# Differential attention with 64-row score matmuls, tiles taken in pairs, and a rearranged output chain

**Profiler page.** How to read it: one execution, slowest core, us unless ns; L and a number is a source line. 1 busy time by engine, 2 the same in 40 slices (tenths; PEclk the granted TensorE clock), 3 DMA queues, 4 the chain that set the end, 5 groups by cost and what they waited for, 6 DMA issues and landing times.

```text
span 1647.9 us, 25747 instructions; the slowest of 8 cores (1633.8 to 1647.9 us)
## 1 busy us (share of the span) xinstructions
PE 1454.3 (88%) x8736; PEld 739.9 (45%) x8736; DVE 781.8 (47%) x1202; ACT 715.7 (43%) x1072; POOL 378.1 (23%) x362
## 2 busy tenths in 40 slices
PE   1899888899897999999828988888998889999997
PEld 1345555544343444444314455555443434444443
DVE  4415655775374224422644166656853732253226
ACT  5336566655352223322362365566454522232223
POOL 0001001124042333333300011001230513333333
PEclk9899999999998999999958999999999989999999
DMA  9421011103312453544230210011031134356442
GB/s 249 58 26 14 1 27 27 27 1 44 56 30 40 76 79 59 87 87 62 45 61 13 27 14 13 16 26 27 1 71 29 30 58 73 69 123 130 77 81 103
DMA packets 43566, 88.05 MB, mean 53 GB/s; under 512 B 2480, under 2 KB 33968, under 8 KB 39344
## 3 DMA queue, kind: packets, MB, share of 16 engines
q0 software_dynamic: 36816, 65.62, 25.0%
q1 hardware_dynamic: 6336, 20.12, 3.5%
q10 hardware_dynamic: 288, 0.66, 0.2%
HBM read 143.62 MB, written 8.39 MB: 92 GB/s over the span
## 4 chain that ended last, share of the span: by engine, by line
PE 68%; DVE 14%; issue 9%; DMA 4%; ACT 3%; POOL 1%; DVEq 1%; SPq 1%; ACTq 0%; POOLq 0%
PE PS L434 19%; PE PS L222 13%; PE PS L444 9%; PE PS L229 7%; PE PS L278 6%; PE PS L329 5%; PE PS L311 5%; DVE OT L870 2%; DMA X<-x 1%; DMA RING<-w_c 1%; DVE XS L678 1%; DVE OS L708 1%; ACT PTB L517 1%; PE PS L458 1%; PE PS L252 1%
## 5 line engine op out<-in xcount | busy, mean ns | idle before, releaser
L434 PE MATMUL PS<-HT,RING 128*128 128x512 bf16 x1536 | 348.5, 384 | 7.8 <-DVE YC L835 4.3
L517 ACT ACTIVATE PTB<-PS 128x1024 bf16<-128x1024 f32 (+1 forms) x320 | 271.6, 894 | 156.4 <-PE PS L311 94.1
L852 DVE TENSOR_TENSOR M<-PS,GT 128x512 f32<-128x512 f32 x192 | 132.5, 691 | 371.7 <-PE PS L444 274.8
L222 PE MATMUL PS<-HT,RING 128*128 128x512 bf16 x1280 | 287.7, 383 | 4.5 <-DVE YA L701 4.2
L600 ACT ACTIVATE GT<-PS,VPP 128x512 bf16<-128x512 f32 x192 | 131.5, 687 | 349.7 <-PE PS L434 349.7
L434 PEld LDWEIGHTS PS<-HT,RING 128*128 128x128 bf16 x1536 | 151.6, 99 | 194.4 <-issue 18.0
L222 PEld LDWEIGHTS PS<-HT,RING 128*128 128x128 bf16 x1280 | 124.9, 99 | 152.6 <-issue 10.9
L329 PE MATMUL PS<-VA,PTB 128*128 128x130 bf16 x2176 | 179.6, 221 | 10.7 <-DVE OS L708 9.8
L311 PE MATMUL PS<-QK 128*128 128x512 bf16 (+3 forms) x640 | 174.4, 349 | 15.6 <-ACT PTB L517 15.4
L329 PEld LDWEIGHTS PS<-VA,PTB 128*128 128x128 bf16 x2176 | 141.8, 98 | 67.2 <-issue 17.5
L970 POOL TENSOR_TENSOR M<-M 128x512 f32<-128x512 f32 x64 | 80.7, 1260 | 283.4 <-DVE M L852 283.4
(11 more groups left out here) (109 smaller groups left out, 1637.9 us busy)
## 6 DMA issues: line engine op xcount, KB each, us to landing
RING<-w_c POOLq DMA_DIRECT2D x32, 1152.0 KB, 9.9
RING<-w_in_p POOLq DMA_DIRECT2D x14, 1024.0 KB, 11.0
X<-x SPq DMA_DIRECT2D x16, 512.0 KB, 13.9
RING<-w_out_p POOLq DMA_DIRECT2D x8, 1024.0 KB, 9.8
y<-X SPq DMA_DIRECT2D x16, 512.0 KB, 2.7
RING<-w_in_p POOLq DMA_DIRECT2D x8, 512.0 KB, 5.7
GREP<-post_g_rep SPq DMA_DIRECT2D x2, 512.0 KB, 4.1
GREP<-pre_g_rep ACTq DMA_DIRECT2D x1, 512.0 KB, 5.5
```

The costliest lines, as they stand in the source:

```text
L222: ins = pe.matmul(out=PS[:, b, :], lhsT=W[:, k, col0:col0 + 128], rhs=HT[:, k, tb * 512:(tb + 1) * 512], start=(k == 0), stop=(k == 7))
L434: ins = pe.matmul(out=PS[:, b, :], lhsT=W[:, (n * 8 + k) * 128:(n * 8 + k + 1) * 128], rhs=HT[:, k, tb * 512:(tb + 1) * 512], start=(k == ...
L517: drain(act.activation(out=M.PTB[:, g % 3, :, c0:512], in_=PS[:, b - 1:b + 1, c0:512], func=AF.Exp, scale=0.125), b)
L852: drain(dve.tensor_tensor(out=(M.M0, M.M1, M.M1)[n][:], in0=PS[:, b, :], in1=M.GT[:, n, :], op=ALU.mult), b)
```

**Timings so far.**

| | before |
|---|---|
| time, slowest core, median of 3 | 1648.08 us |
| span of the profiled execution (core 1, the slowest) | 1647.9 us |
| spans of the 8 cores | 1633.8 to 1647.9 us |
| mean granted TensorE clock, by core | 0.960 to 0.965 |
| TensorE matmul busy | 1454.3 us (88%) |
| VectorE busy | 781.8 us (47%) |
| ScalarE busy | 715.7 us (43%) |
| GpSimd busy | 378.1 us (23%) |
| share of TensorE on the chain that ended last | 68% |

**Task.**

```python
D_MODEL, BATCH, SEQ, DEPTH = 1024, 8, 2048, 2        # one batch element of 2048 x 1024 per core
CHUNK, BRANCH_WIDTH, ATT_HEADS, ATT_QK_DIM, ATT_V_DIM = 64, 512, 4, 64, 128

def diff_attention(q, k, v, lam):
    # q, k: (B, H, 2, S, 64); v: (B, H, S, 128)
    ...
        mask = key_chunk[None, :] <= q_chunk[:, None]
        s = jnp.einsum('bhmqd,bhmkd->bhmqk', qb, k).astype(jnp.float32) * scale
        s = jnp.where(mask, s, -jnp.inf)
        p = jax.nn.softmax(s, axis=-1)
        a = p[:, :, 0] - lam * p[:, :, 1]
        return jnp.einsum('bhqk,bhkd->bhqd', a.astype(v.dtype), v)
    ...

def hybrid_layer(x, layer_idx, ...):
    h = rms_norm(x, pre_g)
    z = h @ w_in
    q, k, v, g_a, p_in, g_b, s_u, s_v, g_c = jnp.split(z, offsets, axis=-1)
    ...
    o = diff_attention(q, k, v, lam)
    o = rms_norm(o, subln_g) * (1.0 - lam_init)
    y_a = o.transpose(0, 2, 1, 3).reshape(B, S, BRANCH_WIDTH)
    y_b = multi_scale_pool(p_in, pool_w, pool_b, pool_scale)
    y_c = spatial_gating(s_u, s_v, sgu_ln_g, sgu_ln_b, sgu_w, sgu_b)
    ys = jnp.stack([y_a, y_b, y_c], axis=2) * jax.nn.silu(jnp.stack([g_a, g_b, g_c], axis=2))
    branch = jnp.einsum('bsnw,nwd->bsnd', ys, w_branch)
    gates = jax.nn.sigmoid(h @ w_merge + b_merge).reshape(B, S, N_BRANCH, D)
    out = jnp.sum(gates * branch, axis=2) @ w_out
    return x + rms_norm(out, post_g)
```

**Change tried.** A score matmul now contracts over 64 rows: map 0 lies in rows 0 to 63 of the query and key tiles and map 1 in rows 64 to 127, and the zeroed halves go. TensorE takes two tiles in a row (scores of pair p + 1, weighted sums of pair p, then what is planned behind the pair), and a projection unit is split into two halves of four matmuls, behind different pairs. VectorE drains queries with one copy instead of two, and combines an output block with instructions of 128 columns that each do two operations. The scaling of the output block moves from VectorE to GpSimd. There are four buffers of exponentials instead of three, and two of the combined output instead of one.

```diff
@@ -44,14 +44,32 @@
 
 
 
+PAIRS = len(ITEMS) // 2
 FIRST_QK = [(0, 0), (0, 4), (0, 1), (0, 5)]
 LATER_QK = [(h, u) for h in range(4) for u in (0, 4, 1, 5, 2, 6, 3, 7) if (h, u) not in FIRST_QK]
-BLOCK_END = [g for g, (h, qb, kt, r) in enumerate(ITEMS) if r == 3]
-BACKGROUND = [[] for _ in ITEMS]
-for _n, _hu in enumerate(LATER_QK):
-    BACKGROUND[5 * _n].append(("QK",) + _hu)
-for _n, _g in enumerate(BLOCK_END[:-1]):
-    BACKGROUND[_g + 8].append(("TE", _n // 4, _n % 4))
+
+
+def plan_fills():
+
+    fills = [[] for _ in range(PAIRS)]
+    halves = [(h, u, half) for h, u in LATER_QK for half in range(2)]
+    due = [i if i < 8 else 8 + ((i - 8) * 60) // 47 for i in range(len(halves))]
+    ends = [g // 2 for g, (h, qb, kt, r) in enumerate(ITEMS) if r == 3]
+    blocks = [(e + 3, n) for n, e in enumerate(ends[:-1])]
+    for p in range(PAIRS):
+        while halves and due[0] <= p:
+            h, u, half = halves.pop(0)
+            due.pop(0)
+            fills[p].append(("QK", h, u, half))
+            is_open = half == 0
+        if blocks and blocks[0][0] <= p and not is_open:
+            n = blocks.pop(0)[1]
+            fills[p].append(("TE", n // 4, n % 4, 0))
+    assert not halves and not blocks
+    return fills
+
+
+FILLS = plan_fills()
 
 
 def o_place(j, m):
...
@@ -296,57 +314,61 @@
                                    identity=M.IDENT[:])
             filled(ins, key)
 
-        def scores(g):
-
-            h, qb, kt, r = ITEMS[g]
-            c0 = 128 * max(r, 0)
-            b0 = 2 * (g % 2)
-            wait_drained(("QK", l, h, 4 + kt // 4))
-            wait_drained(("QK", l, h, qb))
-
-            if g < 2:
-                pe.wait_ge(S.drained[b0], B.n[b0])
-            open_bank(("S", l, g), b0 + 1)
-            for m in range(2):
-                ins = pe.matmul(out=PS[:, b0 + m, c0:512], lhsT=M.QK[:, h % 2, 2, kt * 128:(kt + 1) * 128],
-                                rhs=M.QK[:, h % 2, m, qb * 512 + c0:(qb + 1) * 512],
-                                start=True, stop=(r < 0), skip_group_check=True)
+        def scores(p):
+
+            for i in range(2):
+                g = 2 * p + i
+                h, qb, kt, r = ITEMS[g]
+                c0 = 128 * max(r, 0)
+                b0 = 2 * i
+                wait_drained(("QK", l, h, 4 + kt // 4))
+                wait_drained(("QK", l, h, qb))
+                if p == 0:
+                    pe.wait_ge(S.drained[b0], B.n[b0])
+                open_bank(("S", l, g), b0 + 1)
+                for m in range(2):
+                    rows = slice(64 * m, 64 * m + 64)
+                    ins = pe.matmul(out=PS[:, b0 + m, c0:512], lhsT=M.QK[rows, h % 2, 1, kt * 128:(kt + 1) * 128],
+                                    rhs=M.QK[rows, h % 2, 0, qb * 512 + c0:(qb + 1) * 512],
+                                    start=True, stop=(r < 0), skip_group_check=True)
                 if r >= 0:
-                    ins = pe.matmul(out=PS[:, b0 + m, c0:c0 + 64], lhsT=M.MA[:], rhs=M.MB[:],
-                                    start=False, stop=True, skip_group_check=True)
-            filled(ins, ("S", l, g))
-
-        def weighted(g):
-
-            h, qb, kt, r = ITEMS[g]
-            wait_drained(("S", l, g))
-            for j in range(max(r, 0), 4):
-                for m in range(2):
-                    b, c = o_place(j, m)
-                    first = kt == 0 and c == 0
-                    if first:
-                        open_bank(("O", l, h, qb, b), b)
-                    ins = pe.matmul(out=PS[:, b, c:c + 130], lhsT=M.PTB[:, g % 3, m, j * 128:(j + 1) * 128],
-                                    rhs=M.VA[:, kt, h, 0:130], start=first, stop=(r == j), skip_group_check=True)
-                    if (r, j, m) in ((1, 1, 0), (2, 2, 1), (3, 3, 1)):
-                        filled(ins, ("O", l, h, qb, b))
+                    for m in range(2):
+                        rows = slice(64 * m, 64 * m + 64)
+                        ins = pe.matmul(out=PS[:, b0 + m, c0:c0 + 64], lhsT=M.MA[rows, :], rhs=M.MB[rows, :],
+                                        start=False, stop=True, skip_group_check=True)
+                filled(ins, ("S", l, g))
+
+        def weighted(p):
+            for g in (2 * p, 2 * p + 1):
+                h, qb, kt, r = ITEMS[g]
+                wait_drained(("S", l, g))
+                for j in range(max(r, 0), 4):
+                    for m in range(2):
+                        b, c = o_place(j, m)
+                        first = kt == 0 and c == 0
+                        if first:
+                            open_bank(("O", l, h, qb, b), b)
+                        ins = pe.matmul(out=PS[:, b, c:c + 130], lhsT=M.PTB[:, g % 4, m, j * 128:(j + 1) * 128],
+                                        rhs=M.VA[:, kt, h, 0:130], start=first, stop=(r == j), skip_group_check=True)
+                        if (r, j, m) in ((1, 1, 0), (2, 2, 1), (3, 3, 1)):
+                            filled(ins, ("O", l, h, qb, b))
 
         for n, (h, u) in enumerate(FIRST_QK):
             qk_unit(h, u, 4 + n)
         for t in range(12, 16):
             wait_drained(("V", l, t))
-        pe.wait_ge(S.zero, 3 * (l + 1))
+        pe.wait_ge(S.ones, l + 1)
         scores(0)
-        scores(1)
-        for g in range(len(ITEMS)):
-            if g + 2 < len(ITEMS):
-                scores(g + 2)
-            weighted(g)
-            for kind, h, n in BACKGROUND[g]:
+        for p in range(PAIRS):
+            if p + 1 < PAIRS:
+                scores(p + 1)
+            weighted(p)
+            for kind, h, u, half in FILLS[p]:
                 if kind == "QK":
-                    qk_unit(h, n, 7)
+                    for k in range(4 * half, 4 * half + 4):
+                        qk_matmul(h, u, k, 7)
                 else:
-                    te_unit(h, n)
+                    te_unit(h, u)
 
 
         Wp = k8(weights(l, "PIN"), 512)
...
@@ -657,9 +679,7 @@
         dve.tensor_tensor(out=ST[:, 4:5], in0=ST[:, 3:4], in1=ST[:, 2:3], op=ALU.subtract).then_inc(S.lam, 1)
         dve.wait_ge(S.lam, 4 * l + 3)
         dve.tensor_scalar(out=ST[:, 8:9], in0=ST[:, 4:5], scalar1=-lam_init, scalar2=None, op0=ALU.add).then_inc(S.lam, 1)
-        dve.memset(M.QK[64:128, :, 0, :], 0.0).then_inc(S.zero, 1)
-        dve.memset(M.QK[0:64, :, 1, :], 0.0).then_inc(S.zero, 1)
-        dve.memset(M.VA[:, :, :, 128:130], 1.0).then_inc(S.zero, 1)
+        dve.memset(M.VA[:, :, :, 128:130], 1.0).then_inc(S.ones, 1)
 
         def recip(g):
             dve.wait_ge(S.sq, 4 * l + g + 1)
@@ -689,11 +709,7 @@
         def qk_out(h, u):
             b = wait_full(("QK", l, h, u))
             cs = slice((u % 4) * 512, (u % 4 + 1) * 512)
-            if u >= 4:
-                drain(dve.tensor_copy(out=M.QK[:, h % 2, 2, cs], in_=PS[:, b, :]), b)
-            else:
-                dve.tensor_copy(out=M.QK[0:64, h % 2, 0, cs], in_=PS[0:64, b, :])
-                drain(dve.tensor_copy(out=M.QK[64:128, h % 2, 1, cs], in_=PS[64:128, b, :]), b)
+            drain(dve.tensor_copy(out=M.QK[:, h % 2, u // 4, cs], in_=PS[:, b, :]), b)
 
         def te_out(h, qb):
             b = wait_full(("TE", l, h, qb))
@@ -702,7 +718,6 @@
                                            op0=ALU.mult, op1=ALU.mult), b)
 
         def o_out(h, qb, b, n):
-
             wait_full(("O", l, h, qb, b))
             a = 3 * (b - 4)
             drain(dve.tensor_copy(out=M.OS.rearrange("p j m c -> p (j m c)")[:, a * 130:(a + n) * 130],
@@ -710,52 +725,43 @@
 
         def combine(h, qb):
 
+            n = 4 * h + qb
+            if n >= 2:
+                dve.wait_ge(S.onb, 16 * l + n - 1)
             for b in range(4, 7):
                 wait_drained(("O", l, h, qb, b))
             step(dve.reciprocal(out=M.RS[:], in_=M.OS[:, :, :, 128]))
             stepped()
-            step(dve.tensor_scalar(out=M.RS[:, :, 1], in0=M.RS[:, :, 1], scalar1=ST[:, 8:9], scalar2=None, op0=ALU.mult))
-            step(dve.tensor_tensor(out=M.OUN[:], in0=M.OS[:, :, 0, 0:128],
-                                   in1=M.RS[:, :, 0].unsqueeze(2).to_broadcast([128, 4, 128]), op=ALU.mult))
+            for j in range(4):
+                step(dve.tensor_scalar(out=M.T1[:, j, :], in0=M.OS[:, j, 1, 0:128], scalar1=M.RS[:, j, 1:2],
+                                       scalar2=ST[:, 8:9], op0=ALU.mult, op1=ALU.mult))
             stepped()
-            step(dve.tensor_tensor(out=M.T1[:], in0=M.OS[:, :, 1, 0:128],
-                                   in1=M.RS[:, :, 1].unsqueeze(2).to_broadcast([128, 4, 128]), op=ALU.mult))
+            for j in range(4):
+                step(dve.scalar_tensor_tensor(out=M.OUN[:, n % 2, j, :], in0=M.OS[:, j, 0, 0:128],
+                                              scalar=M.RS[:, j, 0:1], in1=M.T1[:, j, :], op0=ALU.mult, op1=ALU.add))
             stepped()
-            step(dve.tensor_tensor(out=M.OUN[:], in0=M.OUN[:], in1=M.T1[:], op=ALU.add))
-            stepped()
```

(65 more changed lines are left out.)

**Predicted.** TensorE was taken to bound attention, unevenly. Per layer 29 (scores) + 28 (waits) - 16 (row-mode changes) = 41 us, 82 in all; with 3 us of zeroing, 1648 - 82 - 3 = 1563 us, range 1520 to 1612.

**Effect.** Slower: a run takes 2.0% more time than it did.

| | before | after |
|---|---|---|
| time, slowest core, median | 1647.76 us | 1682.53 us |
| ratio of after to before | | 1.0205 (95% interval 1.0189 to 1.0222) |
| span of the profiled execution | 1647.9 us (core 1) | 1681.2 us (core 6) |
| spans of the 8 cores | 1633.8 to 1647.9 us | 1667.6 to 1681.2 us |
| TensorE matmul busy | 1454.3 us | 1436.4 us |

The kernel became 34.8 us slower, where 85 us faster was forecast.

A forecast was written before the change was run, and what follows sets the result against it.

The forecast's parts named there:

- half units hide under ScalarE's work: Attention, both layers: half projection units of 0.87 us behind two tiles fit under ScalarE's 1.92 us.
- waits shrink: Attention stage: TensorE's waits and pipeline ends fall from 50 to about 22 us a layer, 28 us saved.
- VectorE's output chain: Attention: the chain gets shorter or moves to GpSimd, off the path; no time was counted for it.
- The 50 us: Attention stage, per layer: what is left beside 190 us of TensorE issue work, taken as waits and pipeline ends.
- the 28 us to be saved: Attention, per layer: the gain forecast from waits shrinking from 50 to about 22 us.
- Scores side by side: Attention scores: two matmuls on separate row halves run together, halving 0.43 us a tile, 29 us a layer saved; assumed.
- The price of changing the row mode: Attention on TensorE: each pair changes twice between 64-row and 128-row matmuls, guessed 0.1 us each, 16 us a layer added.
- Zeroing ahead of layer 1: Ahead of layer 1: zeroing delays the first scaled rows by 3.47 us, of which about 3 us go.
- The gain itself: Attention: net saving of 41 us a layer, 82 us in all.
- The strongest way to slower: Attention: score halves run serially, 160 changes a layer cost 0.3 us each, waits only 10 us shorter: 1724 us; slower 0.07.

**Why the prediction was wrong.**

**The main cause.** The change made the kernel 34.8 us slower (1647.8 to 1682.5 us) because TensorE stands still for one PSUM bank. Projection halves and transposes of finished output blocks share bank 7. The new plan puts 14 of 15 groups of transposes a layer directly behind the second half of a unit, and VectorE drains that half only after what stands ahead in its queue, at a block's end the 3.65 us in which it combines the finished output block. TensorE's waits for this bank rose from 27.6 to 72.6 us over both layers (up to 4.5 us at a time), and around the longest its granted clock was 0.95 ahead of the wait and 0.50 behind it. With the same pairs, halves and 64-row matmuls, but the combination behind the drains in VectorE's queue and at most one use of the bank behind a pair, the waits were 11.6 us and the kernel took 1595 to 1600 us, 49 us faster than before. The order alone gave about 1638 us, the plan alone 1625 us.

**The step that failed** was that half units hide under ScalarE's work and that waits shrink, from about 50 to 22 us a layer. Instead the waits for the shared bank alone rose by 22.5 us a layer. The prediction compared sums of work (TensorE's against ScalarE's) and never asked when the bank that each half or transpose writes comes free again. It also set VectorE's output chain down as off the path, without a reason. VectorE is idle more than half of the time in the attention after (busy 105.7 of 240.1 us), but it worked through its program in order, and one drain behind 3.65 us of combination held TensorE up. Nor was the part that moved to GpSimd off the path: with the schedule mended, the transposes waited 14.6 us for it. Moving the combination behind the drains, with nothing else changed, brought 1682 to about 1638 us; making the combination 0.58 us longer cost 19 us, by the slowest core of those at a comparable clock. The 50 us themselves were partly misread: the stretch that they were taken from reached 15.7 us into the next stage. In the attention of layer 0 itself TensorE was idle 27 us in all (224.3 less 197.2 us), so the 28 us to be saved were more than all of it.

**The clock was left out.** With the combination moved behind the drains, 30 us fewer waits for the bank gave 44 us, and with the plan changed as well, another 31 us fewer gave about 40 us. The surplus fits work at half clock behind the waits; it was not separated from other waits. As an estimate from the granted clock of the stretch, (1 - 0.93) / 0.5 x 240 = 34 us of layer 0's attention passed at the 1.2 GHz level after, (1 - 0.98) / 0.5 x 224 = 9 us before, and (1 - 0.97) / 0.5 x 219 = 13 us with the combination moved. The Trainium skill, TensorE: Matmul & The Clock Gate, Part 1, says that the throttled level is the default state and that activity of the engine releases it. By that rule a wait costs more than its length, and the trace agrees: a group of 16 weighted sums was 1.08 us long at the full clock and 1.92 us long behind a 4.5 us wait and behind a 2.5 us wait.

**Scores side by side: right.** Two maps of 64 rows each do run together. Scores of two full tiles take 0.54 us instead of 0.86 us, 0.11 us of it for a change of row mode. The saving of 29 us a layer before changes stands as an estimate; it was not measured by itself.

**The price of changing the row mode: right.** 0.1 us for each change between 64-row and 128-row matmuls was guessed, from no row, and 0.11 us measured. The Trainium skill, TensorEngine Tiling (Array Packing), Key Properties, says that changing the tiling mode drains TensorE; the trace agrees with 0.11 us at each change. With 64-row scores put alone into the kernel before, tile by tile, a full tile took 0.88 us as it had before, the scores 0.11 us less and the weighted sums 0.11 us more. Taking two tiles in a row halves that price.

**Zeroing ahead of layer 1: right.** The memsets of the zeroed halves are gone. On VectorE, from the first use of the lambda vectors to the first scaled rows, 11.5 us became 8.7 us (834.74 to 846.27 us before, 850.07 to 858.75 us after), 2.85 us for the 3 us forecast.

**The gain itself was over-sized.** Even with the schedule mended the kernel is at 1595 to 1600 us, not 1563 us. Attention then takes 202.0 us in layer 0 against 224.3 us, and 200.8 us in layer 1 against 222.5 us: 22 us less a layer where 41 us were forecast. Scores and changes were to give 29 - 16 = 13 us of that, so if they did, waits and the rest gave about 9 us, not 28.

**The strongest way to slower** was named as serial score matmuls and changes of 0.3 us each. Neither happened; the kernel became slower by the waits for one bank, which the prediction did not name.

**What to carry to other kernels.**

When work is re-planned behind the main loop, list for each piece the bank or buffer that it writes, who drains it, and what stands ahead of that drain in the draining engine's queue; an engine that is busy less than half the time can still hold up the one that bounds the kernel. Never put two users of one bank directly behind each other on the writing engine, and put drains ahead of long work that nobody waits for. Count a wait of several microseconds on TensorE at more than its length, here about 1.3 to 1.5 times (40 us for 31 us of waits, 44 us for 30 us), since work behind it runs at half clock.

**What the runs showed of the hardware.**

Two 64-row matmuls into different banks overlapped fully, with 0.11 us for each change between 64-row and 128-row matmuls (scores of one tile 0.32 us and of two tiles 0.54 us, against 0.43 and 0.86 us with 128 rows): at 512 columns for two maps, followed by eight 130-column matmuls, the gain (0.22 us) and two changes cancel. Behind a 4.5 us wait the granted clock was 0.50 over the next 3.6 us, 0.57 over the 2.1 us behind them, and then 1.00, with TensorE busy almost throughout. Twelve fused instructions of 128 columns took 3.65 us with the reciprocal where the six wide ones took 4.23 us with it.
